# Two neighbouring weight slabs fetched by one transfer, with a ring of 10 slots for 11

## The diff under test

Slabs from the fifth on are taken in pairs, except those of the last two blocks of the stream: the two slabs lie side by side in a 16 KB row of HBM for each partition, and one transfer of 2 MB fills two neighbouring slots. SyncE waits until both slots are free; both slabs share one landing semaphore. The ring has 10 slots, so that no pair wraps around. A slot's landing count is now counted by transfers that begin in it.

```diff
--- before.py
+++ after.py
@@ -43,7 +43,7 @@
 SLAB = KS * NB
 KP = 2
 PIECE = KP * NB
-RING = 11
+RING = 10
 SPLIT_RING = 6
 
 V_BMOD, V_GMIX, V_GFFN, V_GFIN, V_LNG, V_LNB, V_PSC, V_CONV, V_END = 0, 48, 56, 64, 72, 76, 80, 84, 96
@@ -224,14 +224,23 @@
         for kind, b in STREAM:
             starts = slab_starts(kind, b)
             slabs += [(kind, b, k, end - k) for k, end in zip(starts, starts[1:] + [row_tiles(kind, b)])]
+
+        transfers, n = [], 0
+        while n < len(slabs):
+            paired = n >= FIRST_MOD and n + 1 < len(slabs) and slabs[n][:2] not in STREAM[-2:]
+            transfers.append((n, 1 + paired))
+            n += 1 + paired
+        lands, times = {}, [0] * RING
+        for n, count in transfers:
+            times[n % RING] += 1
+            lands.update({n + i: (s_land[n % RING], 16 * times[n % RING]) for i in range(count)})
         slab_of = {(kind, b, k + i): n for n, (kind, b, k, rows) in enumerate(slabs) for i in range(rows)}
 
         before = [sum(len(pieces(a)) for a in range(b)) for b in range(B_END + 1)]
 
         def landed(kind, b, k):
 
-            n = slab_of[kind, b, k]
-            return s_land[n % RING], 16 * (n // RING + 1)
+            return lands[slab_of[kind, b, k]]
 
         def weight(kind, b, k, rows=1):
             i = k % KS
@@ -266,29 +275,37 @@
 
         @block.sync
         def _(sp):
-            for n, (kind, b, k, rows) in enumerate(slabs):
+            for n, count in transfers:
+                kind, b, k, rows = slabs[n]
                 if n == 2:
                     sp.dma_start(early[:, :], d["early"]).then_inc(s_early, 16)
                 if n == 2 * FIRST_MOD:
                     sp.dma_start(late[:, :], d["late"]).then_inc(s_late, 16)
-                if n >= RING:
-
-                    sp.wait_ge(*freed(n - RING))
+                for i in range(n, n + count):
+                    if i >= RING:
+
+                        sp.wait_ge(*freed(i - RING))
                 if kind == "mod":
-                    src = d["w_mod"][b, k // KS][:, k % KS * NB:(k % KS + rows) * NB]
+                    src = d["w_mod"][b]
                 elif kind == "direct":
-                    src = d["w_in"][b, k // KS]
+                    src = d["w_in"][b]
                 elif b < B_PROJ:
-                    src = d["w_in"][DIRECT + b, k // KS]
+                    src = d["w_in"][DIRECT + b]
                 elif b < B_WO:
-                    src = d["w_p"][b - B_PROJ, 0]
+                    src = d["w_p"][(b - B_PROJ) // 2]
                 elif b < B_UP:
-                    src = d["w_o"][b - B_WO, k // KS]
+                    src = d["w_o"][b - B_WO]
                 elif b < B_DOWN:
-                    src = d["w_13"][b - B_UP, k // KS]
+                    src = d["w_13"][b - B_UP]
                 else:
-                    src = d["w_2"][b - B_DOWN, :, k * NB:(k + rows) * NB]
-                sp.dma_start(raw[:, n % RING, k % KS * NB:(k % KS + rows) * NB], src).then_inc(s_land[n % RING], 16)
+                    src = d["w_2"][b - B_DOWN]
+                if count == 1:
+                    to = raw[:, n % RING, k % KS * NB:(k % KS + rows) * NB]
+                    sp.dma_start(to, src[:, k * NB:(k + rows) * NB]).then_inc(s_land[n % RING], 16)
+                else:
+                    rows = SLAB + slabs[n + 1][3] * NB
+                    to = raw[:, n % RING:n % RING + 2, :].rearrange("p n w -> p (n w)")[:, 0:rows]
+                    sp.dma_start(to, src[:, k * NB:k * NB + rows]).then_inc(s_land[n % RING], 16)
             for q in range(2):
                 sp.wait_ge(s_out, q + 1)
                 at_q = slice(q * KW, (q + 1) * KW)
...
-        return laid(w.transpose(3, 0, 2, 1, 4)).reshape(blocks, -1, P, KS * width)
+        return laid(w.transpose(3, 2, 0, 1, 4)).reshape(blocks, P, -1)
...
-        "w_mod": laid(np.asarray(w_mod)[0].T.reshape(MOD_BLOCKS, 2, 2, P, D).transpose(0, 1, 3, 2, 4))
-                 .reshape(MOD_BLOCKS, 2, P, SLAB),
+        "w_mod": laid(np.asarray(w_mod)[0].T.reshape(MOD_BLOCKS, 2, 2, P, D).transpose(0, 3, 1, 2, 4))
+                 .reshape(MOD_BLOCKS, P, 2 * SLAB),
...
-        "w_p": laid(np.stack([slabs(w[0], 2, NB)[q] for q in range(2) for w in (w_pa, w_pb, w_pc)])),
+        "w_p": laid(np.stack([slabs(w[0], 2, NB)[q] for q in range(2) for w in (w_pa, w_pb, w_pc)])
+                    .reshape(3, 2, P, SLAB).transpose(0, 2, 1, 3)).reshape(3, P, 2 * SLAB),
         "w_o": slabs(w_o[0], 2, NB),
-        "w_13": laid(up.transpose(4, 0, 2, 1, 3, 5)).reshape(DFF // HALF, 2, P, SLAB),
+        "w_13": laid(up.transpose(4, 2, 0, 1, 3, 5)).reshape(DFF // HALF, P, 2 * SLAB),
```

## The program it belongs to

```python
mod = c_act @ w_mod + b_mod                      # 1024 x 6144
shift1, scale1, gate1, shift2, scale2, gate2 = mod
h = modulate(rmsnorm(x, g_mix), shift1, scale1)
z = h @ w_in                                     # 1024 x 6144
y_a = gmlp_branch(gelu(u_a), gelu(v_a), ...) @ w_pa
y_b = pool_branch(x_b, pool_w, pool_scale) @ w_pb
y_c = conv_branch(bg_c, cg_c, h_c, conv_w) @ w_pc
merged = g[0] * y_a + g[1] * y_b + g[2] * y_c    # g = sigmoid(gate_logits)
x = x + gate1 * (merged @ w_o)
h = modulate(rmsnorm(x, g_ffn), shift2, scale2)
a, b = split(h @ w_13)                           # 1024 x 5632
x = x + gate2 * ((silu(a) * b) @ w_2)            # 2816 x 1024
return rmsnorm(x, g_final)
```

## The kernel as it stood

| what | value |
|---|---|
| time, median of 3 (lowest to highest) | 304.05 us (303.74 to 304.3) |
| the profiled execution: its own time | 302.75 us |
| its span on the slowest core, all cores | 301.0 us, 298.0 to 301.0 us |
| busy PE, DVE, ACT | 74%, 75%, 50% |
| queue q1 | 96.82 MB, 95.6% of 16 engines |
| chain that ended last, largest shares | DMA 35%, issue 34%, PE 21% |

### Its profile

One profiled execution on the slowest core, in us unless ns is written; L12 is line 12 of the kernel. 1 busy time (PEld: TensorE's weight loads), 2 busy tenths in 40 slices (PEclk: granted clock), 3 DMA queues, 4 the chain that ended last, 5 costly groups with the idle time before them and its releaser, 6 DMA issues.

```text
span 301.0 us, 2665 instructions; the slowest of 8 cores (298.0 to 301.0 us)
## 1 busy us (share of the span) xinstructions
PE 223.9 (74%) x862; PEld 159.8 (53%) x862; DVE 226.4 (75%) x320; ACT 149.3 (50%) x195; POOL 16.3 (5%) x25
## 2 busy tenths in 40 slices
PE   4221098698988948589997809939999999989852
PEld 1220045256463636478875707726888777746531
DVE  0667736648286688879767399799999999898884
ACT  3000245050330616359774353554899999786620
POOL 1010101000002010010003000010000000000000
PEclk9985568688886885658887756867889999999995
DMA  7999999999999999999999999999999999999951
GB/s 180 300 339 342 349 340 344 343 346 343 341 351 299 335 353 334 346 339 348 349 331 342 341 345 319 332 333 341 343 347 346 330 354 339 341 321 307 302 220 35
DMA packets 14848, 97.00 MB, mean 322 GB/s; under 512 B 1649, under 2 KB 1905, under 8 KB 4210
## 3 DMA queue, kind: packets, MB, share of 16 engines
q1 hardware_dynamic: 14832, 96.82, 95.6%
q10 hardware_dynamic: 2, 0.01, 0.0%
HBM read 96.56 MB, written 0.26 MB: 322 GB/s over the span
## 4 chain that ended last, share of the span: by engine, by line
DMA 35%; issue 34%; PE 21%; DVE 7%; SPq 1%; POOL 0%; POOLq 0%; ACT 0%; DVEq 0%; ACTq 0%
DMA raw<-in_w_in 29%; PE bank L761 12%; DMA raw<-in_w_mod 5%; PE bank L725 5%; PE bank L774 4%; DVE w_lo L496 2%; DVE raw L453 2%; SPq L291 1%; DVE part L571 1%; POOL rstd L326 0%; DVE merged L575 0%; DVE merged L571 0%; DVE merged L577 0%; DVE h L559 0%; SPq L271 0%
## 5 line engine op out<-in xcount | busy, mean ns | idle before, releaser
L496 DVE TENSOR_TENSOR w_lo<-raw,w_hi 128x1024 fp32r<-128x1024 f32 x118 | 140.9, 1229 | 38.7 <-ACT w_hi L368 38.3
L368 ACT ACTIVATE w_hi<-raw 128x1024 fp32r<-128x1024 f32 x118 | 120.3, 1052 | 72.8 <-DMA raw<-in_w_in 56.8
L761 PE MATMUL bank<-w_hi,h_hl 128*128 128x512 f32 x168 | 79.7, 474 | 22.0 <-DVE w_lo L496 14.5
L761 PE MATMUL bank<-w_lo,h_hl 128*128 128x512 f32 x168 | 74.6, 444 | 0.0
L453 DVE SCALAR_TENSOR_TENSOR raw<-raw,c_act 128x1024 f32<-128x1024 f32 x48 | 57.3, 1236 | 11.2 <-DMA raw<-in_w_mod 11.1
L761 PEld LDWEIGHTS bank<-w_hi,h_hl 128*128 128x128 f32 x168 | 37.3, 222 | 35.5 <-issue 21.1
L725 PE MATMUL bank<-raw,h 128*128 128x512 f32 x64 | 38.9, 776 | 19.6 <-DMA raw<-in_w_in 19.6
L761 PEld LDWEIGHTS bank<-w_lo,h_hl 128*128 128x128 f32 x168 | 37.6, 224 | 7.0 <-issue 0.8
L774 PEld LDWEIGHTS bank<-stack,halves 128*128 128x128 f32 x232 | 35.7, 223 | 4.2 <-ACT halves L382 1.6
L725 PEld LDWEIGHTS bank<-raw,h 128*128 128x128 f32 x64 | 15.4, 247 | 40.5 <-issue 35.6
L774 PE MATMUL bank<-stack,halves 128*128 128x64 f32 x232 | 34.3, 300 | 0.7 <-ACT halves L382 0.7
(11 more groups left out here) (102 smaller groups left out, 125.3 us busy)
## 6 DMA issues: line engine op xcount, KB each, us to landing
raw<-in_w SPq DMA_DIRECT2D x27, 1024.0 KB, 20.6
raw<-in_w_in SPq DMA_DIRECT2D x24, 1024.0 KB, 30.0
raw<-in_w_mod SPq DMA_DIRECT2D x22, 1024.0 KB, 28.0
raw<-in_w_p SPq DMA_DIRECT2D x6, 1024.0 KB, 30.5
raw<-in_w SPq DMA_DIRECT2D x12, 512.0 KB, 19.4
raw<-in_w_o SPq DMA_DIRECT2D x4, 1024.0 KB, 28.8
raw<-in_w_mod SPq DMA_DIRECT2D x4, 512.0 KB, 16.2
early<-in_early SPq DMA_DIRECT2D x1, 721.0 KB, 11.6
```

The source lines that it names most:

```text
L368: nc.scalar.activation(w_hi[:, (p - 1) % SPLIT_RING, 0:rows * NB], weight("split", b, k, rows), ACT.Copy)\
L496: nc.vector.tensor_tensor(w_lo[:, at_i, 0:rows * NB], weight("split", b, k, rows), w_hi[:, at_i, 0:rows * NB].bitcast(fp32), ALU.subtract) ...
L761: ins = nc.tensor.matmul(total[b % 2][:, :], stationary(b, k0 + k), w[:, at_i, k * NB:(k + 1) * NB], start=i == 0 and k == 0 and w is w_hi ...
```

## A guess before measuring

The prediction took the weight stream to bound the kernel: 40 transfers x 0.13 = 5.3 us less DMA time, of which 4 us was taken, so 304.05 - 4 = 300 us, range 295 to 306.5.

## Timing with the edit

About level: a run takes 0.31% more time than it did.

The change made the kernel slightly slower: 305.19 us (median of 15 runs) against 304.11 us before, ratio 1.0031 with a 95% interval of 1.0017 to 1.0046. On a second chip the changed kernel came to 1.0034 (1.0007 to 1.0062). The ratios leave out the few executions in which one half of the chip ran slower (one of the 15 here); the medians count them. The profiled execution took 304.63 us, its span is 302.9 us.

A forecast was written before the change was run, and what follows sets the result against it.

The forecast's parts named there:

- the mechanism that was to save time: Weight stream: 40 paired transfers with 16 KB rows each save 0.13 us, 5.3 us less DMA time.
- a fixed cost for each row: Weight stream: two half slabs in 4 KB rows cost 0.13 us more than one whole in 8 KB rows.
- 0.13 us a megabyte: Two halves at 1.61 us against one whole slab at 3.09 us; a 16 KB pair saves it once more.
- The stream as the bound: DMA share 1.00 from 60 to 150 us; all of the first 262 us of stream lie on the path.
- The ring of 10 costs nothing: Weight ring: one slot less, with one or two for the pairs, still leaves three of 5.7 slabs waiting.
- The queue stays filled: DMA queue: 5.7 slabs waiting at its shortest; one slot and one or two for pairs taken away leaves three.
- 17.5 us to landing: DMA queue at its shortest: 17.5 / 3.09 = 5.7 slabs still waiting; 30.0 us to landing in the middle.
- the way to lose: Stream no faster with longer rows, VectorE some 3 us later into the stretch at 180 us: 307 us; slower had chance 0.25.
- VectorE's lack of slack: VectorE, busy 27.16, 29.09 and 28.82 us of three 30 us stretches, can give back only 4.9 us.
- My reason for the tail's lower rate: Within the slower case: the tail's 325 GB/s came from late frees, not from row length.

The follow-up runs named there:

- second profile: The changed kernel, unedited, run again on another chip beside the kernel before: ratio 1.0034 (1.0007 to 1.0062); profiled execution 305.74 us.

## Review

### Why the prediction was wrong

**Main cause.** The prediction was 300 us, 4 us faster; measured were 305.19 against 304.11 us. Fetching two neighbouring slabs at once, in rows of 16 KB in place of 8 KB, saves nothing that shows here: with all eight cores streaming the rate goes by bytes. A row of 8 KB took 386 ns in the kernel before and one of 16 KB 770 ns after. With no computation at all, one of eight streaming cores had 324 and 336 GB/s with 8 KB rows, and 326 and 325 with 16 KB rows, while the same program on one core reached 424 and 430. Something the cores share sets the pace, and the fixed cost of a row (6 ns from 8 to 16 KB on the lone core) doesn't show beside it. With the pairs kept but the rows put back to 8 KB the kernel took 1.0022 (0.9995 to 1.0048) of the time before, which agrees; a saving of up to some 0.3% would still fit, one of 1.3% would not. That 305.19 us lies inside the stated range of 295 to 306.5 us is luck of a wide range, since the mechanism that was to save time was absent.

**The step that failed** was to read a fixed cost for each row out of two stretches of one core, 339 GB/s with 8 KB rows and 325 with 4 KB rows, and to carry 0.13 us a megabyte over to 16 KB. The saving from 8 to 16 KB measured 0.0 us a megabyte. The two stretches differ in more than row length. The changed kernel has the same 4 KB rows there and ran at 334 GB/s; by packets, 4 KB took some 198 ns in both kernels, some 3% more for the byte than 8 KB, and nothing of that repeats from 8 to 16 KB. The eight cores of the kernel before had 312 to 335 GB/s in that stretch, a spread larger than the difference I read.

**The stream as the bound: right.** From 60 to 150 us the DMA share stayed at 1.00, and the end moved with the last landing: 2.0 us later on average over the cores, spans 2.1 us longer.

**The ring of 10 costs nothing: right as far as it shows.** With a slot less and nothing else changed the kernel took 0.9986 (0.9963 to 1.0008) of the time before.

**"The queue stays filled": wrong in one place.** I took 17.5 us to landing, counted 5.7 slabs, took two or three away for ring and pairs and held the rest for enough. That is a median of transfers that were issued, and says nothing of when the next can be issued. VectorE is done with the two slabs of the block that comes just ahead of w_13 (mod block 10) some 11 us apart (196.8 and 207.7 us on the worst core of a second profile), and makes the input of the FFN stage between them. Before, SyncE could refill the first slot at once, and its longest wait there was 10.5 us. As a pair both slots wait for the later slab: 14.1 us on that core, 13.2 us on cores with a higher clock. The queue goes through VectorE's pause with one slab less, and it ran dry: for 0.53 us on average over the cores in the first profile (0.00 before), and for 5.65 us on the worst core of the second. With pairs given up from w_13 on, the idle time was 0.05 us and the ratio 1.0008 (0.9986 to 1.0030). As the way to lose I had named a stream that doesn't speed up, which came true, together with VectorE's lack of slack, at 307 us. My reason for the tail's lower rate, slots freed late, doesn't fit: the DMA share there was 0.98 to 1.01 on all cores before. The loss was 1 us, and a dry queue, which I had excluded, is one part of it.

**What stays open.** The dry stretch is shown; that it makes all of the 0.3% isn't. Giving up the pairs from w_13 on also did away with slower packets near the stream's end, worth some 0.7 us by an estimate from their times. The dry stretch also went with the clock. Two 1 MB transfers in the handling of a pair came to 1.0108 where the cores were granted 0.71 to 0.75 ahead of it, with 2.35 us of idle engines, and to 1.0021 at 0.83 to 0.87, with 0.05 us; the kernel before idled 0.00 us at 0.70 to 0.73. No run changes the clock alone. The new layout with single slabs and the old ring took 0.9960 (0.9937 to 0.9983), which is unexplained. In the first profile core 0 ended last, with 0.13 us of idle engines there, though its rate from 210 to 240 us was 326 GB/s against 343 before. Why its packets were slower there, no run isolates.

### What to carry to other kernels

A DMA share of 1.00 says nothing of what limits the engines: before paying for longer rows or larger transfers, stream the same bytes at both sizes with all cores running, since here a lone core showed a saving that eight didn't have. Two slabs may share a transfer only if their users free them together; look for a stage in which the consumer turns to other work between the two, since the queue then goes through that pause with one slab less (here its longest wait grew from 10.5 to 14.1 us). A slope from two stretches of one core needs the same stretch on the other cores beside it.

### What the runs showed that I had not expected

The lone core streams at 424 GB/s with 8 KB rows, eight together at 323 to 339 each. The kernel before had medians from 302.25 to 307.88 us on the chips of this study, a spread of five times the effect studied. Some 6 to 10 us before the stream's end, from the last half slab of w_2 to the first half slab of mod block 11, packets slow down in every kernel: 413 and 431 ns for 8 KB before, 486 and 544 ns after (medians of the cores' means), against some 385 elsewhere. With 2 MB transfers in the old layout it was 483 and 543 ns, with two 1 MB transfers in the handling of a pair 424 and 545 ns in one execution and 406 and 442 in another. The kernels with single slabs up to there had 413 to 454 ns: the ring of 10 alone 425 and 454, the new layout with single slabs 437 and 438. What slows them is open.
